# A first norm on other engines, and w_ada pieces at other places, in an encoder layer on eight cores

## What was changed

The squares of each chunk go to a buffer of their own, and TensorE sums the chunks in PSUM with 16 matmuls of ones; VectorE adds no squares there. x times rs moves from GpSimd to VectorE, between the dots, each chunk into a buffer of its own, which lies in the piece of w_ada that its first dot has used. packA is loaded ahead of x and c behind x's third chunk; ScalarE's silu of c stands behind five squares, and its table loads are drawn forward. The first three weight blocks are issued after x's chunk 5, w_ada piece (1, 3) and w_ada piece (1, 6) have landed. The second half of x is issued after the first norm's sum, since the squares lie in its place. The 56 later dots stand at other places: 27, 2 and 27 in the first pass's up stage, its down stage and the second pass's up stage, where there were 22, 13 and 21.

```diff
-    XSQ = view(182 * K, F32, [2, 512]); XRS = view(186 * K, F32, [2, 512])
-    XTM = [view(178 * K, F32, [2, 512]), view(190 * K, F32, [2, 512])]
+    XRS = view(186 * K, F32, [2, 512])
+    XSQ = [view(32 * K + c * 4 * K, F32, [2, 512]) for c in range(NCH)]
+    XNM = [view(88 * K + c * 4 * K, F32, [2, 512]) for c in range(NCH)]
...
     def sp_prologue(sp):
-        sp.dma_start(out=SCB, in_=cb_d).then_inc(CBL.sem, CBL.up('all', 16))
+        sp.dma_start(out=PA, in_=pa_d).then_inc(PAL.sem, PAL.up('all', 16))
         for c in range(0, NCH, 2):
             x_first(sp, c)
-        sp.dma_start(out=PA, in_=pa_d).then_inc(PAL.sem, PAL.up('all', 16))
+            if c == 2:
+                sp.dma_start(out=SCB, in_=cb_d).then_inc(CBL.sem, CBL.up('all', 16))
...
+        sp.wait_ge(NSS.sem, NSS.at((0, 'first')))
         for c in range(NCH):
             sp.dma_start(out=X1[:, 2:4, c, :], in_=x_v[:, c, 1024:2048].rearrange("p (g s) -> p g s", g=2)).then_inc(
...
-    ADA_PLACES = ([(0, 'u', i) for i in range(2 * NFC) if i % 2]
-                  + [(0, 'd', i) for i in range(2 * NCH) if i not in (1, 2, 3)]
-                  + [(1, 'u', i) for i in range(2 * NFC - 2) if i % 2 == 0])
+    ADA_PLACES = ([(0, 'u', i) for i in range(2 * NFC) if (i % 2 if i < 16 else i % 3)]
+                  + [(0, 'd', i) for i in (6, 10)]
+                  + [(1, 'u', i) for i in range(2 * NFC - 4) if i % 3 < 2])
...
-    def dve_first_add(dve, c):
-        dve.wait_ge(NSQ.sem, NSQ.at((0, 'first', c)))
-        if c >= 2:
-            dve.wait_ge(FAD.sem, FAD.at((0, 'first', c - 1)))
-        dve.tensor_tensor(out=XSQ, in0=XSQ, in1=XTM[c % 2], op=ALU.add).then_inc(FAD.sem, FAD.up((0, 'first', c)))
...
-        pe.wait_ge(FAD.sem, FAD.at((0, 'first', NCH - 1)))
-        for g in range(2):
-            mm = pe.matmul(ps(6 + g), lhsT=ONESF, rhs=XSQ[:, g, :], start=True, stop=True)
+        for c in range(NCH):
+            pe.wait_ge(NSQ.sem, NSQ.at((0, 'first', c)))
+            for g in range(2):
+                mm = pe.matmul(ps(6 + g), lhsT=ONESF, rhs=XSQ[c][:, g, :], start=(c == 0), stop=(c == NCH - 1))
...
-    def pool_first_normed(pool, c):
-
-        if c == 0:
-            pool.wait_ge(NRS.sem, NRS.at((0, 'first')))
-            pool.wait_ge(FAD.sem, FAD.at((0, 'first', NCH - 1)))
-        if c >= 2:
-            pool.wait_ge(HTD.sem, HTD.at((0, 'first', c - 2)))
-        pool.tensor_tensor(out=XTM[c % 2], in0=X1[:, 0:2, c, :], in1=XRS, op=ALU.mult).then_inc(NMP.sem, NMP.up(c))
+    def dve_first_normed(dve, c):
+        if c == 0:
+            dve.wait_ge(NRS.sem, NRS.at((0, 'first')))
+        dve.wait_ge(ADV.sem, ADV.at((0, c)))
+        dve.tensor_tensor(out=XNM[c], in0=X1[:, 0:2, c, :], in1=XRS, op=ALU.mult).then_inc(NMF.sem, NMF.up(c))
...
-                elif j == 1:
-                    for c in range(NCH):
-                        pool_first_normed(pool, c)
+                elif j == 0:
+                    pool.wait_ge(XL[0][5].sem, XL[0][5].at('in'))
+                else:
+                    pool.wait_ge(WAL[1][3 * j].sem, WAL[1][3 * j].at('in'))
...
             for c in range(NCH):
+                if c == 5:
+                    act_silu_c(act)
                 act_first_square(act, c)
...
-            for c in range(1, NCH):
-                dve_first_add(dve, c)
-            for c in range(NCH):
+            for c in range(3):
                 dve_ada_dot(dve, 0, c)
                 dve_ada_dot(dve, 1, c)
                 dve_mod_first(dve, c)
+            dve_first_normed(dve, 0)
+            for c in range(3, NCH):
+                for k in {3: (1, 2), 4: (3,), 5: (4,), 6: (5,), 7: (6,)}[c]:
+                    dve_first_normed(dve, k)
+                dve_ada_dot(dve, 0, c)
+                dve_ada_dot(dve, 1, c)
+                dve_mod_first(dve, c)
+            dve_first_normed(dve, 7)
```

More of the change, by code:

```diff
@@ L144, in write_program @@
     PA = const(F32, [PA_N]); PB = const(F32, [PB_N]); IDB = const(BF16, [128])
-    MOD = const(F32, [72]); WARM = const(F32, [1]); NA = const(F32, [24]); HG = const(F32, [24])
+    MOD = const(F32, [72]); WARM = const(F32, [3]); NA = const(F32, [24]); HG = const(F32, [24])
     EPSC = const(F32, [1]); NLAM = const(F32, [1]); LTMP = const(F32, [8]); POSI = const(I32, [NT])
@@ L253, in write_program @@
     SIC, EPC, MODS = sig('silu_c'), sig('eps_set'), sig('mod_step')
-    NMP = sig('norm_mult_pool')
+    NMF = sig('norm_mult_first')
     ADV = sig('ada_dot')
@@ L419, in act_first_square @@
         act.wait_ge(XL[0][c].sem, XL[0][c].at('in'))
[L420 to L423, removed]
-    def dve_first_add(dve, c):
-        dve.wait_ge(NSQ.sem, NSQ.at((0, 'first', c)))
-        if c >= 2:
-            dve.wait_ge(FAD.sem, FAD.at((0, 'first', c - 1)))
-        dve.tensor_tensor(out=XSQ, in0=XSQ, in1=XTM[c % 2], op=ALU.add).then_inc(FAD.sem, FAD.up((0, 'first', c)))
+        act.activation(out=XSQ[c], in_=X1[:, 0:2, c, :], func=AF.Square).then_inc(NSQ.sem, NSQ.up((0, 'first', c)))
     def pe_first_sum(pe):
         pe.wait_ge(PAL.sem, PAL.at('all'))
-        pe.wait_ge(FAD.sem, FAD.at((0, 'first', NCH - 1)))
-        for g in range(2):
-            mm = pe.matmul(ps(6 + g), lhsT=ONESF, rhs=XSQ[:, g, :], start=True, stop=True)
+        for c in range(NCH):
+            pe.wait_ge(NSQ.sem, NSQ.at((0, 'first', c)))
+            for g in range(2):
+                mm = pe.matmul(ps(6 + g), lhsT=ONESF, rhs=XSQ[c][:, g, :], start=(c == 0), stop=(c == NCH - 1))
         mm.then_inc(NSS.sem, NSS.up((0, 'first')))
     def act_first_rs(act):
-        act.wait_ge(EPC.sem, EPC.at('set'))
+        act.activation(out=WARM[:, 1:2], in_=EPSC, func=AF.Ln)
         act.wait_ge(NSS.sem, NSS.at((0, 'first')))
@@ L444, in act_first_rs @@
         act.activation(out=XRS, in_=XRS, func=AF.Exp, scale=-0.5).then_inc(NRS.sem, NRS.up((0, 'first')))
-        act.activation(out=WARM, in_=EPSC, func=AF.Silu)
-    def pool_first_normed(pool, c):
+        act.activation(out=WARM[:, 2:3], in_=EPSC, func=AF.Silu)
+    def dve_first_normed(dve, c):
         if c == 0:
-            pool.wait_ge(NRS.sem, NRS.at((0, 'first')))
-            pool.wait_ge(FAD.sem, FAD.at((0, 'first', NCH - 1)))
-        if c >= 2:
-            pool.wait_ge(HTD.sem, HTD.at((0, 'first', c - 2)))
-        pool.tensor_tensor(out=XTM[c % 2], in0=X1[:, 0:2, c, :], in1=XRS, op=ALU.mult).then_inc(NMP.sem, NMP.up(c))
+            dve.wait_ge(NRS.sem, NRS.at((0, 'first')))
+        dve.wait_ge(ADV.sem, ADV.at((0, c)))
+        dve.tensor_tensor(out=XNM[c], in0=X1[:, 0:2, c, :], in1=XRS, op=ALU.mult).then_inc(NMF.sem, NMF.up(c))
     def act_first_modulate(act, c):
-        act.wait_ge(NMP.sem, NMP.at(c))
+        act.wait_ge(NMF.sem, NMF.at(c))
         act.wait_ge(MODS.sem, MODS.at(('na', 'first', c)))
-        act.activation(out=XHT[:, :, c, :], in_=XTM[c % 2], func=AF.Identity, scale=NA[:, c:c + 1],
+        act.activation(out=XHT[:, :, c, :], in_=XNM[c], func=AF.Identity, scale=NA[:, c:c + 1],
                        bias=MOD[:, c:c + 1]).then_inc(HTD.sem, HTD.up((0, 'first', c)))
@@ L498, in act_rs @@
         if n == 0:
-            act.wait_ge(NMP.sem, NMP.at(NCH - 1))
+            act.wait_ge(NMF.sem, NMF.at(NCH - 1))
         elif g >= 2:
@@ L637, in act_ffn @@
         if n == 0:
-            act_silu_c(act)
+            act.wait_ge(EPC.sem, EPC.at('set'))
+            act.activation(out=WARM[:, 0:1], in_=EPSC, func=AF.Silu)
             for c in range(NCH):
+                if c == 5:
+                    act_silu_c(act)
                 act_first_square(act, c)
```

## The computation

```python
mod = (jax.nn.silu(c) @ w_ada[l] + b_ada[l]).reshape(b, N_MOD, 1, D_MODEL)
sh1, sc1, g1, sh2, sc2, g2, sh3, sc3, g3 = [mod[:, i] for i in range(N_MOD)]
h = rmsnorm(x, norm_ffn1[l]) * (1.0 + sc1) + sh1
x = x + 0.5 * g1 * swiglu(h, ffn1_w1[l], ffn1_w3[l], ffn1_w2[l])
h = rmsnorm(x, norm_mix[l]) * (1.0 + sc2) + sh2
x = x + g2 * token_mixing(h, ...)
h = rmsnorm(x, norm_ffn2[l]) * (1.0 + sc3) + sh3
x = x + 0.5 * g3 * swiglu(h, ffn2_w1[l], ffn2_w3[l], ffn2_w2[l])
# swiglu(h, w1, w3, w2) = (silu(h @ w1) * (h @ w3)) @ w2
# per core: x 2048 x 1024 f32, hidden width 2816, w_ada 1024 x 9216 f32
```

## Where the time went without the edit

| what | us |
|---|---|
| time, median of 3 runs (lowest to highest) | 1798.08 (1714.28 to 1901.4) |
| time of the profiled execution | 1712.92 |
| its span, slowest core (all cores) | 1711.4 (1699.1 to 1711.4) |
| TensorE busy with matmuls | 1598.5 (93%) |
| VectorE / ScalarE / GpSimd busy | 772.3 / 636.8 / 288.7 |
| TensorE busy from 0.00 to 33.00 / from 33.00 to 84.60 | 0.00 / 24.16 |
| DMA engines' mean busy share from 33.00 to 84.60 / from 245.00 to 350.00 | 0.99 / 0.84 |

### Profiler output for the unedited kernel

The page is one execution under the profiler, slowest core; times in us unless marked ns, Lnnn a source line. Parts: engine busy times, 40 slices in busy tenths (PEclk is TensorE's granted clock), DMA queues, the critical chain, the costliest instruction groups (busy, mean ns, idle before and its releaser), DMA issues.

```text
span 1711.4 us, 28410 instructions; the slowest of 8 cores (1699.1 to 1711.4 us)
## 1 busy us (share of the span) xinstructions
PE 1598.5 (93%) x9928; PEld 786.1 (46%) x9928; DVE 772.3 (45%) x1522; ACT 636.8 (37%) x958; POOL 288.7 (17%) x358
## 2 busy tenths in 40 slices
PE   0499999899998989999999889999999999999998
PEld 0144443344443455556555554444444444444444
DVE  3734433444366475555555785455522212211211
ACT  3322211222242766777666873225322221211100
POOL 0500101000112140101244542101100101000100
PEclk9899999999999999999999999999999999999999
DMA  9976849767737120000101217447354445644533
GB/s 254 266 162 148 176 115 209 189 149 155 134 86 143 25 34 6 2 2 2 26 2 20 39 21 147 100 69 169 57 97 79 73 70 114 137 80 81 94 71 96
DMA packets 61114, 166.71 MB, mean 97 GB/s; under 512 B 6576, under 2 KB 10800, under 8 KB 60976
## 3 DMA queue, kind: packets, MB, share of 16 engines
q0 software_dynamic: 34416, 92.32, 32.9%
q1 hardware_dynamic: 25472, 70.47, 12.6%
q10 hardware_dynamic: 1088, 2.10, 0.5%
HBM read 240.39 MB, written 16.78 MB: 150 GB/s over the span
## 4 chain that ended last, share of the span: by engine, by line
PE 83%; DMA 5%; DVE 5%; issue 4%; ACT 2%; POOL 1%; DVEq 0%; SPq 0%; ACTq 0%; POOLq 0%
PE pp L605 17%; PE pp L609 17%; PE pp L631 16%; PE pp L910 9%; PE pp L1147 6%; PE pp L1617 5%; PE pp L1118 4%; PE pp L1662 3%; DMA arena<-w_ada 2%; DMA arena<-xT 2%; PE pp L1631 1%; PE pp L1640 1%; PE pp L999 1%; DVE arena L329 1%; DMA arena<-f1w 1%
## 5 line engine op out<-in xcount | busy, mean ns | idle before, releaser
L605 PE MATMUL pp<-arena 128*128 128x512 bf16 x1376 | 327.1, 380 | 9.7 <-DMA arena<-f1w 7.5
L609 PE MATMUL pp<-arena 128*128 128x512 bf16 x1376 | 325.4, 379 | 0.0
L631 PE MATMUL pp<-arena 128*128 128x512 bf16 x1408 | 308.8, 382 | 8.8 <-DVE arena L706 8.3
L694 DVE TENSOR_TENSOR arena<-arena,pp 128x512 bf16<-128x512 f32 x176 | 120.9, 688 | 405.1 <-PE pp L609 392.5
L654 ACT ACTIVATE arena<-pp 128x512 f32<-128x512 f32 x176 | 104.9, 597 | 459.9 <-PE pp L605 458.3
L1128 ACT ACTIVATE arena<-pp 128x1024 bf16<-128x1024 f32 x256 | 250.7, 1022 | 67.3 <-PE pp L1118 66.2
L631 PEld LDWEIGHTS pp<-arena 128*128 128x128 bf16 x1408 | 138.1, 98 | 180.4 <-issue 18.6
L605 PEld LDWEIGHTS pp<-arena 128*128 128x128 bf16 x1376 | 134.8, 98 | 174.0 <-issue 13.1
L609 PEld LDWEIGHTS pp<-arena 128*128 128x128 bf16 x1376 | 134.8, 98 | 162.8 <-issue 1.1
L910 PE MATMUL pp<-arena 128*128 128x512 bf16 (+1 forms) x896 | 183.2, 354 | 4.9 <-DMA arena<-w_qk 4.1
L1147 PE MATMUL pp<-arena 128*128 128x129 bf16 x2048 | 160.2, 221 | 8.6 <-DVE arena L1168 8.5
(11 more groups left out here) (155 smaller groups left out, 1317.6 us busy)
## 6 DMA issues: line engine op xcount, KB each, us to landing
arena<-w_ada SPq DMA_DIRECT2D x72, 512.0 KB, 9.3
arena<-f1w POOLq DMA_DIRECT2D x44, 512.0 KB, 10.6
arena<-f2w POOLq DMA_DIRECT2D x44, 512.0 KB, 7.1
x_kept<-arena SPq DMA_DIRECT2D x32, 256.0 KB, 6.8
arena<-x_kept SPq DMA_DIRECT2D x16, 512.0 KB, 5.1
outT<-arena SPq DMA_DIRECT2D x16, 512.0 KB, 4.0
arena<-xT SPq DMA_DIRECT2D x12, 512.0 KB, 19.7
arena<-f1w POOLq DMA_DIRECT2D x16, 384.0 KB, 14.2
```

The source lines that it names most:

```text
L605: mm = pe.matmul(ps(2 * q), lhsT=W1s[n][j % 3][:, k, fl * 128:(fl + 1) * 128], rhs=HTG[n][half][:, k, :], start=(k == 0), stop=(k == NCH - 1))
L609: mm = pe.matmul(ps(2 * q + 1), lhsT=W3s[n][j % 3][:, k, fl * 128:(fl + 1) * 128], rhs=HTG[n][half][:, k, :], start=(k == 0), stop=(k == N ...
L631: mm = pe.matmul(ps(4 + half), lhsT=W2s[n][j % 2][:, f, dl * 128:(dl + 1) * 128], rhs=GT[n][:, f, half * 512:(half + 1) * 512], start=(f = ...
L694: dve.tensor_tensor(out=GT[n][:, f, half * 512:(half + 1) * 512], in0=SL[n][q], in1=ps(up_bank(n, tg, m) + 1), op=ALU.mult).then_inc(GLU.s ...
```

## On the chip

The edit hardly moved the run time (-0.46%).

The changed kernel takes 1705.24 us (median of all 16 runs, lowest 1702.92) against 1713.35 us of the kernel before (median of all 16 runs, lowest 1707.96). The ratio is 0.9954, with a 95% interval from 0.9944 to 0.9964: about 8 us faster. The profiled execution took 1706.36 us, with a span of 1704.7 us on its slowest core.

The account below looks back on a forecast made before the run. It took the first stretch to be bounded by the VectorE and GpSimd chain and by DMA engines 0.99 busy; 7 us at the start plus 6 in the down products, 13 off 1714.28, gave 1701 us, range 1684 to 1785.

Parts of the forecast that it names:

- 7 us at the start: First stretch: of 17 us gained by TensorE's start at 84.61 us, 7 counted; first staged w_ada dot expected near 82 us.
- 6 us in the down products: Down products: of TensorE's 8.3 us wait for VectorE's residual additions behind w_ada dots, 6 us saved with 2 of 13 dots left.
- strongest way to slower: Up products: staged pieces come as late for 46 denser dots, 0.64 us each, 29 us, giving 1730 us; no chance given.
- First four units ending near 67 instead of 77 us: First up units: with GpSimd out, VectorE's dots and multiplies take some 30 us from near 30 us, ending near 67.
- Second weight block in time: First stretch: the second weight block, issued some 20 us sooner, should be there, ending TensorE's 7.5 us wait for it.

## Review

### Why the prediction was right in its total and wrong in its terms

The prediction said 13 us off the time, near 1701 us: 7 us at the start and 6 us in the down products. The time is 1705.24 us, about 8 us less than before, inside the range. Both terms missed, in opposite directions, so the total came close by luck; and the range, 1684 to 1785 us, was wide enough to hold even the 1730 us of its strongest way to slower.

The main cause of the gain is the new places of the w_ada dots. With them alone the old kernel took 0.9912 of its time, about 15 us less, because VectorE no longer stands between two residual additions of the first down stage waiting for a w_ada piece: it had waited nearly 27 us so, and TensorE 7.1 us behind it. That stage went from 87.3 to 77.0 us. The rest of the change, the first norm and the early weights, gave back about half: all together measures 0.9954, and with the second and third weight blocks issued late again 0.9923.

- **First four units ending near 67 instead of 77 us: about right.** They end at 69.2 us (median of the cores; 75.5 before), a gain of 6 us where 10 were expected. x times rs costs 1223 ns on VectorE instead of 2863 on GpSimd, and the small additions between the dots fell from 1378 to 164 ns.
- **Second weight block in time: right.** TensorE's wait of 7.5 us for it is gone; the fifth unit begins 14.5 us earlier.
- **Start counted at 7 us net, with the first staged w_ada piece near 82 us: wrong, and this step set the error.** The mechanism was named (earlier weights share the DMA engines, VectorE's dot waits and holds the gated product), but the piece was expected under 4 us later. It was used at 93.70 us, 15.3 us later than before. TensorE waited 19.25 us, came back at half clock, and the seventh unit began 4.6 us later than before, the first down stage 7.2 us later. With the second and third weight blocks issued late again, SyncE issued x's second half in 18.95 us instead of 33.69, and the seventh unit began at 92.6 us. With no dot ahead of the tenth unit it began at 77.3 us, so the early start was there to be had, and the wait of the first staged dot took it; that kernel took 0.9891 of the time before.
- **The first norm's speed was worth nothing by itself.** With the reworked norm and the second weight block issued at 69 us, as before, the fifth and seventh units begin at 83.7 and 92.6 us; with the old norm and the same places, at 83.6 and 92.4 us. The first four units end sooner (69.7 instead of 76.1 us), and TensorE then waits longer for the block (15.37 instead of 7.7 us on the slowest cores). The DMA engines are 0.99 busy from 33 to 84.6 us in the kernel before, and the loads ahead of the second weight block and of the staged pieces are the same in both. The chain that the change shortened ran beside that limit; this reading is argued from these rows, and no run took loads away to test it.
- **Down products counted at 6 of 8.3 us: too small.** The stage became 10.3 us shorter. The prediction counted the waits alone, of which 7.1 us were in this stage; behind them the granted clock was lower (0.90 over the stretch), and 22 matmuls took 6.24 to 6.57 us instead of 4.76. The up stage of the second pass gave 3.6 us more; it had begun with short waits (0.7 to 4.9 us by core) and now has none.
- **The strongest way to slower, 29 us for late pieces at the denser up dots: did not happen.** With the new places alone TensorE waited 1.3 us for gated products in all. The one long wait of the changed kernel, 19.25 us, stands behind the first staged dot, whose place (1) the kernel before had too.

The total came close because an overrated start (a gain of 7 us predicted, a loss of about 7 measured) met an underrated second half (6 predicted, 13.9 measured: 10.3 + 3.6). Together that is 6.7 us in the profiled executions, beside about 8 us by the ratio.

The Trainium skill states under "DMA: Bandwidth & Descriptors", section "Queues, rings and completion order", that each DMA engine takes turns between the queues that have work, a packet at a time. The issue of x's second half, 33.69 us with weight loads on the other queue and 18.95 without, agrees: a queue that gets work early takes its share from what was moving already.

### What to carry to other kernels

Where the DMA engines are busy without a pause, moving a transfer forward moves another one back: list what stands behind it in the other queue, and which engine waits for that in order, before counting the wait that goes away. A dot or other side work that waits for its own transfer belongs where the main engine has slack behind it; put between two steps that TensorE waits for, as in the first down stage here, its wait is paid by TensorE and again in clock. When a change has two parts, measure each alone: here one part was worth 15 us, and the whole 8.

### What the runs showed of the hardware

- SyncE's issue of a load is itself held up when its queue is behind: 8 loads of 512 KB were issued in 18.66 us while GpSimd's queue issued nothing and in 33.69 us beside four weight loads (512 KB written, twice that read), some 15 us for four; with the weight loads issued late again it took 18.95 us, and with them early but no dot in the first nine units 34.91. So the time at which a later load is issued depends on what the other queue moves.
- After a wait of 19.25 us TensorE ran 8 matmuls in 3.57 us instead of 1.89 (granted clock 0.55 from 85 to 105 us); after waits of only 3.3 to 3.7 us in the first down stage of the kernel before, 22 matmuls took 6.2 to 6.6 us instead of 4.76 (granted clock 0.90).
- An addition of two columns on VectorE took 1378 ns on average where GpSimd multiplied beside it and 164 ns without the multiplies.
